# Hybrid mLSTM and GLA decoder block on eight cores: decay product in rounded row blocks, early loads and splits in another order

**Profiler page.** How to read it: one execution, slowest core, us unless ns; L and a number is a source line. 1 busy time by engine, 2 the same in 40 slices (tenths; PEclk the granted TensorE clock), 3 DMA queues, 4 the chain that set the end, 5 groups by cost and what they waited for, 6 DMA issues and landing times.

```text
span 746.0 us, 12378 instructions; the slowest of 8 cores (742.8 to 746.0 us)
## 1 busy us (share of the span) xinstructions
PE 729.4 (98%) x4928; PEld 661.9 (89%) x4928; DVE 535.5 (72%) x929; ACT 425.6 (57%) x757; POOL 123.5 (17%) x185
## 2 busy tenths in 40 slices
PE   7999899999999999999999999999999999999996
PEld 7998798989898988899988898998889998899985
DVE  2789587877787878986559887677666866666554
ACT  4676764544535454555566566666556755655552
POOL 6001323141415130800720001000000000000000
PEclk9999999999999999999999999999999999999999
DMA  8284415021653204163353335554565566666641
GB/s 215 78 39 78 68 49 95 21 58 57 34 82 48 68 2 170 50 176 114 87 179 95 115 125 193 172 174 123 181 172 170 182 188 194 181 191 196 194 145 56
DMA packets 47865, 89.74 MB, mean 120 GB/s; under 512 B 3360, under 2 KB 10672, under 8 KB 47680
## 3 DMA queue, kind: packets, MB, share of 16 engines
q1 hardware_dynamic: 46896, 87.21, 44.3%
q0 software_dynamic: 768, 1.74, 0.9%
q10 hardware_dynamic: 144, 0.00, 0.0%
HBM read 87.89 MB, written 1.05 MB: 119 GB/s over the span
## 4 chain that ended last, share of the span: by engine, by line
PE 56%; DVE 4%; ACT 0%; issue 0%; DVEq 0%
PE pair L1705 17%; PE pair L1706 17%; PE pair L1707 17%; DVE kc L1196 1%; PE pair L1961 1%; DVE px L1235 1%; PE pair L1976 1%; PE pair L2046 1%; DVE w_lo L1383 1%; PE pair L2125 0%; PE pair L2033 0%; PE pair L2106 0%; PE pair L2105 0%; ACT rows L641 0%; PE pair L2082 0%; PE pair L2120 0%
## 5 line engine op out<-in xcount | busy, mean ns | idle before, releaser
L1383 DVE SCALAR_TENSOR_TENSOR w_lo<-raw,gains,w_hi 128x512 fp32r<-128x512 f32 x176 | 130.9, 776 | 47.0 <-ACT w_hi L641 46.7
L641 ACT ACTIVATE w_hi<-raw,gains 128x512 fp32r<-128x512 f32 x176 | 121.5, 721 | 60.7 <-PE pair L1707 59.6
L1705 PE MATMUL pair<-xt_hi,w_hi 128*128 128x256 f32 (+1 forms) x384 | 108.1, 281 | 0.5 <-DVE px L1235 0.4
L1706 PE MATMUL pair<-xt_lo,w_hi 128*128 128x256 f32 (+1 forms) x384 | 108.0, 281 | 0.0
L1707 PE MATMUL pair<-xt_hi,w_lo 128*128 128x256 f32 (+1 forms) x384 | 107.7, 281 | 0.0
L1381 DVE TENSOR_TENSOR w_lo<-raw,w_hi 128x512 fp32r<-128x512 f32 x80 | 55.0, 692 | 48.7 <-ACT w_hi L641 48.7
L641 ACT ACTIVATE w_hi<-raw 128x512 fp32r<-128x512 f32 x80 | 50.4, 633 | 54.8 <-PE pair L1707 54.8
L1705 PE MATMUL pair<-xt_hi,wk_hi 128*128 128x260 f32 x256 | 76.0, 297 | 5.1 <-DVE wk_lo L1125 4.5
L1707 PE MATMUL pair<-xt_hi,wk_lo 128*128 128x260 f32 x256 | 73.9, 289 | 0.0
L1706 PE MATMUL pair<-xt_lo,wk_hi 128*128 128x260 f32 x256 | 73.8, 288 | 0.0
L1705 PEld LDWEIGHTS pair<-xt_hi,w_hi 128*128 128x128 f32 x384 | 72.3, 188 | 1.2 <-DVE px L1235 0.6
(11 more groups left out here) (356 smaller groups left out, 1881.5 us busy)
## 6 DMA issues: line engine op xcount, KB each, us to landing
raw<-in_w SPq DMA_DIRECT2D x64, 512.0 KB, 4.8
raw<-in_w_in SPq DMA_DIRECT2D x27, 512.0 KB, 4.6
raw<-in_xt SPq DMA_DIRECT2D x24, 260.0 KB, 8.1
xr<-in_xrows SPq DMA_DIRECT2D x4, 1024.0 KB, 7.0
raw<-in_wk_x SPq DMA_DIRECT2D x8, 512.0 KB, 4.9
raw<-in_w_out SPq DMA_DIRECT2D x8, 512.0 KB, 5.3
raw<-in_wq_x SPq DMA_DIRECT2D x8, 512.0 KB, 4.8
raw<-in_wv_x SPq DMA_DIRECT2D x8, 512.0 KB, 4.9
```

Source lines behind the costliest of these rows:

```text
L641: return nc.scalar.activation(to, src, func, **kw)
L1383: ins = stt(out=w_lo[:, n % RING, :], in0=src, scalar=gains[:, gain, kt:kt + 1], in1=hi, op0=ALU.mult, op1=ALU.subtract)
L1705: mm(dst, left_hi, right_hi, start=start, stop=False, skip_group_check=True)
L1706: mm(dst, left_hi, right_lo, start=False, stop=False, skip_group_check=True)
```

**Timings so far.**

| | before |
|---|---|
| median of 3 runs | 747.85 us (747.71 to 748.15) |
| profiled execution, own time | 747.73 us |
| span of its slowest core (core 7) | 746.0 us |
| spans of all cores | 742.8 to 746.0 us |
| TensorE busy, of the span | 729.4 us, 98% |
| VectorE busy | 535.5 us, 72% |
| ScalarE busy | 425.6 us, 57% |
| GpSimd busy | 123.5 us, 17% |
| mean granted clock of core 7 | 0.994 |

**Task.**

```python
h = rmsnorm(x, mix_norm_g[l])
u = h @ w_in[l]
mq, mk, mv, mo, mi, mf, gq, gk, gv, gr, ga = jnp.split(u, IN_SPLIT_IDX, axis=-1)
qk = jax.nn.silu(causal_conv(jnp.concatenate([mq, mk], axis=-1), conv_w[l], conv_b[l]))
log_i = (mi + mlstm_i_b[l]).astype(f32)
log_f = jax.nn.log_sigmoid((mf + mlstm_f_b[l]).astype(f32))
log_a = jax.nn.log_sigmoid((ga @ gla_wa2[l] + gla_ba[l]).astype(f32)) / GLA_TAU   # the decay, ga is 16 wide
# GLA:   S_t = diag(exp(log_a_t)) S_{t-1} + k_t v_t^T
# mLSTM: C_t = f_t C_{t-1} + i_t k_t v_t^T, stabilised by a running maximum
```

**Change tried.** The decay product takes operands rounded for the faster matmul: the 128 rows are now four blocks of 32, in which the gate product repeats the decay columns; block 1 of the gates is replaced by the rest that rounding left, and the last block of the small weights by its rest. ScalarE makes the rounded gates (`gates_high`) and VectorE the rest (`gate_rests`). The loads of the GLA key weights wait for key weights to land, and with them, in the same queue, the rows of group 1. The splits of group 0's rows, parts of group 0's and 1's order and the gates of group 1 are moved; group 2's token rests are made by VectorE in place of GpSimd.

```diff
-R_I, R_A, R_F, G_PART = 0, 4, 32, 64
+R_I, R_A, R_F, R_A2, G_PART, G_BLOCK = 0, 4, 32, 36, 64, 32
...
+        wa_r = sb("wa_r", [G_ROWS, 2 * P], F32R)
+        gz = sb("gz", [G_ROWS, OWN], F32R)
# (wgk_raw shares its place with kt_hi on, no longer with xn_hi)
# SyncE
             for half in range(2):
                 cut = slice(half * KT // 2, (half + 1) * KT // 2)
+                raw_loaded(sp, 1 + half)
                 sp.dma_start(wgk_raw[:, cut, :], ...).then_inc(wgk_in[half], 16)
             load_rows(1)
# GpSimd
-            for first in (0, G_PART):
+            for first in range(0, G_ROWS, G_BLOCK):
                 pool.dma_start(wa2[first + R_A:first + R_A + RANK, :], A["gla_wa2"]).then_inc(wa_in, 16)
...
+                if g == 1:
+                    pool.wait_ge(xt_lo_ready, KT // 2)
                 tt(gk[:], gk[:], ekw[:], ALU.mult).then_inc(gkw_ready, 1)
-                if g:
+                if g > 1:
                     xt_low(g + 1)
# ScalarE
+            def gates_high(g):
+                read_out(act, f"gates{g}")
+                run(gz[:], gT[:], ACT.Copy).then_inc(gz_hi, 1)
             def row_logs(g):
+                if g != 1:
+                    gates_high(g)
...
             def conv_silu(turn, to, ready):
                 for m in range(2):
+                    if turn == 0 and m == 1:
+                        gates_high(1)
...
-                    run(wg[:, :, 0:G_PART], wg_raw[:], ACT.Copy).then_inc(gate_w_hi, 1)
+                    run(wg[:, :, 0:R_A2], wg_raw[:, :, 0:R_A2], ACT.Copy).then_inc(gate_w_hi, 1)
+                    again = wg[:].rearrange("p k (b n) -> p k b n", b=2)[:, :, :, R_A2:R_A2 + RANK]
+                    run(again, over(wg_raw[:, :, R_A:R_A + RANK].unsqueeze(2), [P, KT, 2, RANK]), ACT.Copy).then_inc(gate_w_hi, 1)
...
                 run(wgk_hi[:, kt, :], wgk_raw[:, kt, :], ACT.Copy, scale=gains[:, N_MIX, kt:kt + 1]).then_inc(pre_hi, 1)
+            act.wait_ge(rstd_ready, 1)
+            split_rows(0)
+            act.wait_ge(wa_in, 16 * (G_ROWS // G_BLOCK))
+            run(wa_r[:], wa2[:], ACT.Copy).then_inc(wa_hi, 1)
             for k in range(KT // 2):
                 turned_high(1, k)
...
             decay_exps(0)
-            split_rows(0)
             key_silus(0)
# VectorE
-            def gate_sums(g):
+            def gates_out(g):
                 use = f"gates{g}"
                 filled(dve, use)
                 tt(gT[:], bank(use)[:, 0, 0:OWN], rbc[:, g % 2, HALO:], ALU.mult).then_inc(free_of(use), 1)
+            def gate_sums(g):
+                if g != 1:
+                    gates_out(g)
+                read_out(dve, f"gates{g}")
...
+            def gate_rests(g):
+                second = slice(G_BLOCK, 2 * G_BLOCK)
+                dve.wait_ge(gz_hi, g + 1)
+                tt(gz[second], gT[second], gz[second].bitcast(F32), ALU.subtract).then_inc(gz_ready, 1)
...
+            low_gla_weights(range(KT))
             rbc_out(0)
             conv_in("K010", 0, 0)
             conv_in("K230", 0, 1)
-            low_gla_weights(range(KT))
+            dve.wait_ge(wa_hi, 1)
+            last = slice(G_ROWS - G_BLOCK, G_ROWS)
+            tt(wa_r[last], wa2[last], wa_r[last].bitcast(F32), ALU.subtract).then_inc(wa_ready, 1)
             gate_sums(0)
             for k in range(KT // 2):
                 turned_low(1, k)
+            gate_rests(0)
...
             next_maximum(0)
+            split_rows(0, range(0, 1))
             decay_sums(0)
             variance(("group", 1))
-            conv_taps(0, 0, kc, HEADS)
             weights_out(0)
             next_scale(1)
+            conv_taps(0, 0, kc, HEADS)
+            rbc_out(1)
+            split_rows(0, range(1, TILES))
+            gates_out(1)
             conv_taps(0, 1, kc, HEADS)
-            rbc_out(1)
             gate_sums(1)
             conv_in("K011", 1, 0)
-            split_rows(0)
             low_gla_keys(0)
+            gate_rests(1)
...
             conv_taps(1, 1, kc, HEADS)
+            for k in range(KT // 2):
+                n = EARLY_AT["xt", 2, k]
+                dve.wait_ge(xt_hi_ready, KT // 2 * 2 + k + 1)
+                two = slice(2 * k, 2 * k + 2)
+                tt(xt_lo[:, two, :], raw[:, n % PAIRS, :, 0:WIDE], xt_hi[:, two, :].bitcast(F32),
+                   ALU.subtract).then_inc(xt_lo_ready, 1)
             add_keys(0)
             for g in range(2, G_OWN):
                 rbc_out(g)
+                if g == 2:
+                    weights_out(g - 1)
                 split_rows(g - 1)
                 gate_sums(g)
-                weights_out(g - 1)
+                if g > 2:
+                    weights_out(g - 1)
+                gate_rests(g)
                 gate_scans(g)
...
             weights_out(g - 1)
+            gate_rests(g)
             gate_scans(g)
+            conv_in(f"K01{g}", g, 0)
...
-            conv_in(f"K01{g}", g, 0)
             decay_mins(g)
# TensorE
             def decay_product(g):
-                read_out(pe, f"gates{g}")
+                pe.wait_ge(gz_ready, g + 1)
                 for j in range(2):
-                    ins = mm(both(use)[:, j * OWN:(j + 1) * OWN], wa2[:, j * P:(j + 1) * P], gT[:], start=True, stop=True)
+                    ins = mm(both(use)[:, j * OWN:(j + 1) * OWN], wa_r[:, j * P:(j + 1) * P], gz[:], start=True, stop=True)
```

More of the change, by code:

```diff
@@ L227, in program @@
         wk_lo = sb("wk_lo", [P, KT, COLS], F32R, early)
-        staged = ExitStack()
-        wgk_raw = sb("wgk_raw", [P, KT, 256], F32, staged)
-        staged.close()
         xn_hi = sb("xn_hi", [P, TILES, D], F32R, early)
@@ L236, in program @@
         gt_lo = sb("gt_lo", [P, TILES, 256], F32R, early)
+        staged = ExitStack()
+        wgk_raw = sb("wgk_raw", [P, KT, 256], F32, staged)
+        staged.close()
         kt_hi = sb("kt_hi", [P, TILES, COLS], F32R, early)
@@ L330, in program @@
         ident_made, first_in = sem("ident_made"), sem("first_in")
-        wg_in, wa_in, gain_in, gates_added, gate_w = (
-            sem(n) for n in ("wg_in", "wa_in", "gain_in", "gates_added", "gate_w"))
+        wg_in, wa_in, gain_in, gates_added, gate_w, wg_clear, wa_hi, wa_ready, gz_hi, gz_ready = (
+            sem(n) for n in ("wg_in", "wa_in", "gain_in", "gates_added", "gate_w", "wg_clear", "wa_hi", "wa_ready",
+                             "gz_hi", "gz_ready"))
         rows_in = [sem(f"rows_in{k}") for k in range(2)]
@@ L512, in _ @@
             link(nc.gpsimd.memset(wg_raw[:], 0.0))
+            nc.gpsimd.memset(wg[:].bitcast(F32), 0.0).then_inc(wg_clear, 1)
             link(nc.gpsimd.memset(ones[:], 1.0))
@@ L724, in decay_logs, with split_rows @@
                 run(decay[:], decay[:], ACT.Ln, bias=1.0).then_inc(la_log, 1)
+            def split_rows(g):
+                if g:
+                    filled(act, f"n{g - 1}")
+                for i in range(TILES):
+                    run(xn_hi[:, i, :], group_rows[g % 2][:, i, :], ACT.Copy,
+                        scale=rstd2[g % 2][:, i:i + 1]).then_inc(xn_hi_ready, 1)
             act.dma_start(gains[:, N_MIX, :], A["mix_norm_g"]).then_inc(gain_in, 16)
@@ L741, in _ @@
                     act.wait_ge(gate_w, 1)
-                    run(wg[:, :, 0:G_PART], wg_raw[:], ACT.Copy).then_inc(gate_w_hi, 1)
+                    act.wait_ge(wg_clear, 1)
+                    run(wg[:, :, 0:R_A2], wg_raw[:, :, 0:R_A2], ACT.Copy).then_inc(gate_w_hi, 1)
+                    again = wg[:].rearrange("p k (b n) -> p k b n", b=2)[:, :, :, R_A2:R_A2 + RANK]
+                    run(again, over(wg_raw[:, :, R_A:R_A + RANK].unsqueeze(2), [P, KT, 2, RANK]), ACT.Copy).then_inc(gate_w_hi, 1)
                 early_high(wk_hi, range(k, k + 1))
@@ L752, in _ @@
             act.wait_ge(const_in, 16 * N_CONST)
[L754 to L760, removed]
             def split_gla_keys(g):
@@ L1150, in gate_sums @@
                 tt(gT[:], bank(use)[:, 0, 0:OWN], rbc[:, g % 2, HALO:], ALU.mult).then_inc(free_of(use), 1)
-                read_out(dve, use)
+            def gate_sums(g):
+                if g != 1:
+                    gates_out(g)
+                read_out(dve, f"gates{g}")
                 for at in (R_I, R_F):
@@ L1260, in _ @@
             dve.wait_ge(gate_w_hi, 1)
-            tt(wg[:, :, G_PART:], wg_raw[:], wg[:, :, 0:G_PART].bitcast(F32), ALU.subtract).then_inc(gate_w_lo, 1)
+            tt(wg[:, :, G_PART:G_PART + R_A2], wg_raw[:, :, 0:R_A2], wg[:, :, 0:R_A2].bitcast(F32), ALU.subtract)\
+                .then_inc(gate_w_lo, 1)
             def add_gla(j, g):
@@ L1277, in add_keys, with split_rows @@
                 ins.then_inc(free_of(use), 1)
-            def split_rows(g):
-                for i in range(TILES):
+            def split_rows(g, tiles=range(TILES)):
+                for i in tiles:
                     dve.wait_ge(xn_hi_ready, TILES * g + i + 1)
@@ L1862, in _ @@
             spread("rbc0", TILES)
+            pe.wait_ge(gate_w_hi, 2)
```

(2 more changed lines are left out.)

**Outcome.** Run time went down by 0.88%.

The changed kernel took 740.86 us (median of 4 runs, 740.63 to 743.2) against 747.78 us before: the ratio is 0.9912, with a 95% interval of 0.9894 to 0.9929. Of the runs further down, one of 806.06 us (the change without its hold of the loads) and one of 778.88 us (the kernel before, on a second chip) had cores 0 to 3 at a mean clock of 0.87 and 0.93, and they are left out where these cores are compared.

What follows compares the result with a forecast made beforehand. TensorE, busy 98% of the span, was taken to set the time. Savings of 5.0 (decay product), 3 (held loads) and 3.5 us (group 2), less about 0.5 for new waits, took 747.85 to 736.8 us; range 732.5 to 741.5.

Steps and rivals of the forecast that it cites:

- that of group 2: Group 2's gate product: rests about 4 us sooner on VectorE than GpSimd save 3.5 us of idle time, stretching and clock.
- that of the decay product: Decay product in every group: two rounded matmuls, about 0.40 us, replace four fp32 passes, 1.02 us, saving 5.0 us.
- that of the held loads: First key product: key weights land earlier, saving 3 us of 6.2 (4.5 wait, 1.7 clock), as part only moves.
- eight groups save 8 x 0.62: Decay product: each of the eight groups gains the full 0.62 us, about 5.0 us together.
- the two added steps on ScalarE and VectorE: Before the decay product: they have some 6 us of other products to hide behind in most groups.
- holding the other loads back should land the key weights earlier: First key product, where TensorE waits 4.5 us for key weights: delaying other loads shortens this; 3 us counted.
- The way to the other side: Late GLA weights stall TensorE before group 0's GLA product, its clock drops, longer decay chain eats 5 us: near 750 us.

**Why the prediction was right about the direction, and where its sum failed.**

Three terms are used here. A group's scale product is the matmul that spreads the scales of its rows over the columns; it opens the group's work on TensorE, so it serves as a mark. The turned sums are the transposes behind the last group's sums. The second chip is the one on which parts of the change were taken back one at a time; there cores 4 to 7 lose 5 us and more late in the kernel to a lower clock, so kernels are compared by the slowest of cores 0 to 3: 747.2 us before the change, 740.0 after it.

The forecast was 736.8 us, with 732.5 to 741.5 as its range; 740.86 us lies in the range, near its upper end, and the gain is 6.9 us and not 11.0. Of the three terms that were added up, that of group 2 came out, that of the decay product was too large, and that of the held loads was not there. A loss of 2.9 us, where TensorE's clock falls near 381 us, was not in the sum. A start that was 2.1 us shorter on the slowest core made up for most of it; that was luck, as its length goes with which cores' clock falls.

- **The main cause of the gain: group 2's rests and the decay product.** From the start of group 0's scale product to the turned sums, the cores took 299.6 to 302.7 us before and 293.0 to 293.4 after. On the cores that ended last in the two profiles it is 301.2 and 293.1, 8.1 us less: 1.9 us in groups 0 and 1, 3.8 in group 2, 2.4 in groups 3 to 6, nothing in group 7. A start shorter by 2.1 us comes on top, and 2.9 us are lost near 381 us, which leaves 7.1 us, by rounding, between spans of 746.0 and 738.9 us. On the second chip the slowest of cores 0 to 3 ended 3.9 us later with the fp32 decay product alone put back, and 2.0 us later with group 2's rests alone put back on GpSimd.
- **Group 2: 3.5 us forecast, 2.2 to 5.2 measured.** The forecast was that VectorE would make group 2's token rests about 4 us sooner than GpSimd, so that TensorE neither waits for them nor loses its clock. Counted from group 2's scale product they were done 3.4 us sooner. With these rests back on GpSimd alone, the stretch from group 2's to group 3's scale product grew from 40.4 to 42.6 us on a core with full clock, and to 44.1 to 45.6 us where the clock fell. So 2.2 us are idle time and stretching, and a fall adds 1.5 to 3.0. In the kernel before six cores of eight fell there; in the changed one none does. The step holds, and idle time, stretching and clock belonged together.
- **The decay product: 5.0 us forecast, 3.2 measured.** The step "eight groups save 8 x 0.62" failed in its eight. With the fp32 product back alone, groups 3 to 6 took 0.65 us more each, so the price was right. But the last group takes 47.0 us with either product: with the fast one TensorE waits 0.3 us for VectorE's input to the convolution, and the second half of the key product starts only 0.05 us sooner. Later in that group TensorE waits for VectorE's additions to the sums, 0.8 us with either product and 0.4 before the change. In group 2 the saved time is lost too (40.4 us with the fast product, 39.9 with the slow one): the gate product starts 0.85 us behind the scale product in place of 0.4, as it waits for ScalarE's copies of the first sums, and the sums with the keys take 11.3 us in place of 10.9. That the two added steps on ScalarE and VectorE would hide behind other products came true: TensorE never waits for the rounded gates.
- **The held loads: 3 us forecast, none that can be told from noise measured.** The step "holding the other loads back should land the key weights earlier" failed. With the hold taken out alone the slowest of cores 0 to 3 ended at 739.9 us against 740.0, group 0's scale product began at 24.2 us against 24.0 (medians of cores), and the splits of the weights that TensorE waits for longest began at 13.4 and 13.3 us. In the profiled runs the slowest core's start was 2.1 us shorter than before, but the median of the cores went only from 25.1 to 24.8 us. Starts spread over 4 us among the cores in either kernel (23.6 to 27.5 and 22.6 to 26.3), as the clock falls on some of them and not on others: on five of eight in the changed kernel's profile, on four before.
- **Not in the sum: the new order of splits and gates.** Groups 0 and 1 took 23.1 and 28.3 us before the change, and 22.7 and 27.9 us with the change and the fp32 product, so 0.8 us remain for the rest of the change. No run took the new order back alone.
- **Not foreseen: on the first chip the end is set by cores whose clock falls near 381 us.** That costs 1.5 to 3.0 us of 74.8. It follows a 2 us piece of matmuls that use 4 rows. It fell on 19 of 48 cores in the six profiles with that piece whole and on none of 16 with it cut into four. The cut costs 1.1 us itself, and the slowest of cores 0 to 3 ended at 739.4 us with it against 740.0, which is not clear of noise. Before, the fall did not set the end: the two cores that had it, 743.2 and 743.5 us, had not fallen near 80 us. Of the 13 cores that fell near 80 us in the kernel before or with the rests on GpSimd, one fell near 381 as well; of the 35 others with the piece whole, 18 did. So part of what the fall near 80 us gave back is lost again at 381, on the cores that end last. Why a fall at the one place goes with none at the other is open; no run tested it.
- **The way to the other side did not come.** It was that late GLA weights stall TensorE and that the decay product waits for its longer chain; the later GLA weights stalled nothing, and TensorE never waits for the rounded gates.

In the Trainium skill, the page "TensorE: Matmul & The Clock Gate", section "What's actually happening", says that a monitor sets the clock, 1.2 or 2.4 GHz, by how busy TensorE has been. With the falls near 16 and 80 us, which came after waits of 2.3 us and of four pieces of up to 0.5 us, this case's traces agree, though other cores waited as long near 16 us and kept their clock (2.9 us on core 2 before the change). Near 381 us they do not, read by the busy time: TensorE is busy for 12.00 of 12.00 us and its clock is 0.72 there. By that rule the changed kernel's slowest core would have ended 2.9 us sooner, and the trace decides against it.

**What to carry to other kernels.**

A gain that is to be had on each core counts only as far as the core that ends last has it: cut the span at a few fixed matmuls and compare all cores, since here the falls of the clock chose which core ended last. A saving per group counts only for the groups whose next step TensorE sets; look at each group's following wait before multiplying (two of eight groups gave nothing here). Loads held back help only what lands sooner for it, so look first at whether the load that is waited for shares its time with them.

**What the runs showed of the hardware that was not expected.**

The clock fell to half behind 1.99 us of matmuls that use 4 of 128 rows, with no wait near, on 19 of 48 cores. In pieces of a quarter, 0.69 us each, with 0.9 us from the start of a gate tile's 128-row matmuls to the next piece, it did not fall on any of 16 cores, in two profiles. That the few rows are what counts, and not another property of the piece, no run shows.

On the second chip the granted clock was 0.81 in stretches between 440 and 590 us, on cores 4 to 7 most. With the changed kernel the part from the memory's scale product to the end took 344.1 to 344.7 us on cores 0 to 3 and 349.9 to 350.3 on cores 4 to 7, against 342.5 on the first chip. Every kernel profiled there shows it, but not by the same amount (up to 352.6 us on cores 4 to 7), so differences of whole times below 3 us on that chip say little without cores 0 to 3. The Trainium skill's page "TensorE: Matmul & The Clock Gate", section "Seeing it yourself", tells of a peak-current limiter that takes a whole die to 13/16 of the clock, which is 0.81; the second chip agrees with the level, and on the first chip, with the same work on all cores, no run shows it.
